# Which activation table a norm asks for ahead of its logarithm

## The chip, the cores and the metric

The kernel runs on one core of one Trainium2 chip. The metric is the device time of one execution in microseconds (us), given as the median over runs. Five engines work side by side and meet only at semaphores: TensorE (PE, with its weight loads as PEld), VectorE (DVE), ScalarE (ACT), GpSimd (POOL) and SyncE (SP). SP and POOL issue DMAs.

## What is computed

The reference chains two transformer-like blocks over 512 latent tokens and 256 context tokens, each token 1024 wide. Every norm in it is a root-mean-square norm:

```python
def rms_norm(x, g):
    xf = x.astype(F32)
    y = xf * lax.rsqrt(jnp.mean(xf * xf, axis=-1, keepdims=True) + NORM_EPS)
    return (y * g.astype(F32)).astype(x.dtype)
```

The first block is: norm, a wide projection, an RWKV branch and a state-space (SSM) branch, a merge of the two with a norm inside, a norm of the merged result, a norm ahead of the experts, and a 16-expert mixture whose result is normed again. The second block has two layers: windowed attention with normed queries and keys, then a gated linear recurrence (HGRN). A convolutional gated feed-forward part with a norm of its own follows each.

## The kernel before

The program is a row of stages, one behind the other. Each stage is one block with its own instruction stream on each engine. At a stage's end all engines meet at a barrier, so a stage begins when the slowest engine of the one before is through. In order: two small stages, `norm_chain` called "i" (norm and wide projection), `rwkv`, `ssm`, `merge_chain` called "mc", `moe` (tiles `ex_`), `norm_chain` called "q", `attention` (tiles `at_`), `ffn_chain` (tiles `f_`, 768 tokens), `hgrn`, and `ffn_chain` again (512 tokens).

Activations are kept with channels on the partitions: 8 tiles of 128 channels by 512 or 768 tokens. In the dense stages i, mc, q and the two f stages, weights stream in as units of 128 x 1024 or 128 x 1408. For every unit SP issues the load (L1882), ACT makes the high part (`hi_part`, L1887), DVE the low part (`lo_part`, L1892), and PE multiplies in three passes (`products`, L1903). A load waits until PE has used the unit that had its buffer, so weight traffic follows PE.

A norm over channels is done so. ACT squares the 8 (or 16) tiles, one by one. PE adds over the partitions by multiplying with a matrix of ones, either each square (L2238) or, where DVE has added them up (L2231), their sum and the last square (L2243, L2246; in the f stages L1999, L2002). ACT then takes the logarithm of the sums and, behind a drain, the exponential of minus half of it. That is 1/sqrt. DVE multiplies the tiles by it, ACT scales and shifts them, ACT and DVE split them into high and low part, and PE's next products start when the first tile is split. `RowNorm.root` (L2251, L2253) does this in stages i (one norm), mc (three: b, o, x) and q (two: d, x); `norm` in `ffn_chain` (L2044, L2046) does it twice in the first f stage and once in the second. These are nine norms:

```python
        act.activation(self.rstd, self.sums[:, 0:n], ACT.Ln, scale=1.0 / (self.count * P), bias=self.eps[:])
        act.drain()
        act.activation(self.rstd, self.rstd, ACT.Exp, scale=-0.5).then_inc(self.rooted, 1)
```

ACT evaluates a function from the table set that is loaded. Sets have names, and functions may be in several. A load is an instruction of ACT's stream (ACT_TABLE_LOAD in the profile). Some are asked for in the code by `preload_act_table_set`; the others are put in by the compile step where an activation needs a function that the set in force lacks, and the profile shows these under the activation's line. Each of the nine norms asks for the set `natural_log` ahead of its last square (L2222, L2036). The RWKV and HGRN stages ask for `natural_log_exp_and_others` ahead of their logarithms (L449, L507, L2864). The attention stage asks for nothing: for each of four groups of heads it takes logarithms (L1660, L1663) and an exponential (L1666) for the norm of queries and keys, and exponentials for the softmax (L1675, L1676); the norm of a group is slotted between the score tiles of the group before, on double-buffered tiles. Its other functions on ACT are squares and copies.

Of the kernel before, what the change touches and what calls it, by code (L numbers as in the profile page):

```python
# [1462 lines left out]
def attention(nc, qkv, sinks, gains, consts, o_out):  # L1463
# [12 lines left out]
    with Stage(nc) as ctx:  # L1476
# [75 lines left out]
        with nc.Block() as block:  # L1552
# [95 lines left out]
            def _(act):  # L1648
# [44 lines left out]

                act.wait_ge(S["eps_done"], 1)
                square(0)
                for s in STEPS:
                    if kind(s) == "pair" and len(turns(pair_of(s)[1])) > 1:
                        copy_turned(s)
                    if kind(s + 2) == "pair":
                        exponentials(s + 2)  # L1700
                        if slots[s + 2][2] == 1 and slots[s + 2][1] + 1 < GROUPS:
                            square(slots[s + 2][1] + 1)
                    elif kind(s + 2) in ("sums_q", "sums_k"):
                        logs(s + 2)
                    if kind(s - 1) == "pair":
                        outputs(s - 1)
# [202 lines left out]
def ffn_chain(nc, name, tokens, o_in, w_o, x_in, up, conv, down, x_out, gate_mod, first, second, tail=()):  # L1909
# [17 lines left out]
    with Stage(nc) as ctx:  # L1927
# [44 lines left out]
        with nc.Block() as block:  # L1972
            @block.sync
            def _(sp):
                w.load(sp, 0)
                for c in range(4):
                    k = slice(2 * c, 2 * c + 2)
                    sp.dma_start(o_raw[:, k], o_in[:, k, 0:tokens]).then_inc(in_loaded[c], 16)  # L1978
                    if c == 0:
                        w.load(sp, 1)  # L1980
                w.load(sp, 2)
                sp.dma_start(x[:], x_in[:, 0:tokens].rearrange("(k p) t -> p k t", p=P)).then_inc(loaded, 16)
                for n, m in enumerate((gate_mod, (tail and second["mod"]) or first["mod"])):
                    sp.dma_start(mod[:, n].rearrange("p k s -> p (k s)"), m[0]).then_inc(loaded, 16)  # L1984
                    sp.dma_start(bias[:, n], m[1]).then_inc(loaded, 16)
                sp.dma_start(gains[:, 0], first["gain"]).then_inc(loaded, 16)
                sp.dma_start(cpar[:], conv).then_inc(loaded, 16)
                sp.dma_start(ones[:], first["ones"]).then_inc(loaded, 16)
                if to_tail:
                    sp.dma_start(gains[:, 1], second["gain"]).then_inc(loaded, 16)  # L1990
                for u in range(3, len(units)):
                    w.load(sp, u)
# [39 lines left out]
            @block.scalar  # L2032
            def _(act):
                def square(p, c):
                    if c == KD - 1:
                        act.preload_act_table_set("natural_log")  # L2036
                    act.wait_ge(x_upd[p], c + 1)
                    if c >= 3:
                        act.wait_ge(sq_added[p], c - 2)
                    act.activation(sq[1 + (c - 1) % 2 if c else 0], x[:, c], ACT.Square).then_inc(sq_done[p], 1)  # L2040

                def norm(p, f):
                    act.wait_ge(sums_done[p], 1)
                    act.activation(rstd[:], sums[:, 0:tokens], ACT.Ln, scale=1.0 / D, bias=eps[:])  # L2044
                    act.drain()
                    act.activation(rstd[:], rstd[:], ACT.Exp, scale=-0.5).then_inc(rstd_done[p], 1)  # L2046
                    for k in range(KD):
                        act.wait_ge(scaled[p], k + 1)
                        for s, (a, b) in enumerate(spans):
                            act.activation(sq[k % 3][:, a:b], sq[k % 3][:, a:b], ACT.Identity, scale=fac[:, f, s, k:k + 1],  # L2050
                                           bias=mod[:, 0 if p == 0 else 1, (first, second)[p]["shift"] + k, s:s + 1])
                        act.drain()
                        act.copy(x_hi[:, k], sq[k % 3]).then_inc(shifted[p], 1)  # L2053

                w.hi_part(act, 0)
                for c in range(4):
                    act.wait_ge(in_loaded[c], 16)
                    k = slice(2 * c, 2 * c + 2)
                    act.copy(x_hi[:, k], o_raw[:, k]).then_inc(in_hi, 1)
                w.hi_part(act, 1)  # L2060
                act.wait_ge(loaded, total)
                act.wait_ge(mods_done, 1)
                for c in range(KD):
                    w.hi_part(act, c + 2)
                    square(0, c)
                norm(0, 1)
                act.wait_ge(pads, 1)
                for t in range(FT):
                    n = U0 + 2 * t
                    w.hi_part(act, n + 2)  # L2070
                    act.wait_ge(w.used, n + 1)
                    if t:
                        act.wait_ge(conv_done, t)
                    for s, (a, b) in enumerate(spans):
                        act.copy(gate[:, 1 + s + a:1 + s + b], acc[n % 3][:, a:b])
                    act.drain().then_inc(gate_done, 1)
                    act.wait_ge(conv_done, t + 1)
                    act.activation(sg[:, 0:out_w], conved[:, 0:out_w], ACT.Sigmoid).then_inc(sig_done, 1)
                    w.hi_part(act, n + 3)
                act.wait_ge(w.used, D0)  # L2080
                for k in range(FT):
                    act.wait_ge(value_done, k + 1)
                    act.copy(a_buf[:, k], ff[:, k]).then_inc(ff_hi, 1)
                for c in range(KD):
                    w.hi_part(act, D0 + 2 * c + 2)
                    w.hi_part(act, D0 + 2 * c + 3)
                    if to_tail:
                        square(1, c)
                if to_tail:
                    norm(1, 3)  # L2090
                for j, (dst, g, toks) in enumerate(outs):
                    w.hi_part(act, H0 + j + 2)
                    if j % 2 == 0:
                        act.wait_ge(w.used, H0 + j + 1)
                        if j >= 8:
                            act.wait_ge(t_stored[j // 2 % 4], 16 * (j // 8))
                        act.copy(ff[:, j % 8, 0:toks], acc[(D0 + KD + j) % 3][:, 0:toks]).then_inc(t_out[0], 1)
# [108 lines left out]
class RowNorm:  # L2206
# [12 lines left out]

    def square(self, act, k, src):  # L2220
        if k == self.count - 1:
            act.preload_act_table_set("natural_log")  # L2222
        if k >= 3:
            act.wait_ge(self.taken if self.on_pe else self.added, k - 2)
        act.activation(self.slot(k), src, ACT.Square).then_inc(self.squared, 1)
# [1246 lines left out]
```

## Time and profile before

| what | us |
|---|---|
| median of 3 runs | 5192.47 |
| lowest and highest run | 5180.45, 5203.10 |
| profiled execution, first to last instruction | 5216.1 |
| PE busy in it | 4445.1 |
| DVE busy | 2553.7 |
| ACT busy | 1587.3 |
| POOL busy | 544.8 |

The runs come with one device time each. Of the profiled execution the profile gives the span alone, and no other time of its own. It is a separate execution, and its span is longer than each of the three times. Busy time is what an engine spent in instructions. The idle time in brackets in a timeline row is that of the row's engine just before it, with what ended it.

### The profile page before, as it was taken

What the parts mean: (1) busy time and instruction counts of PE and PEld (TensorE: products, weight loads), DVE (VectorE), ACT (ScalarE), POOL (GpSimd) and SP (SyncE); (2) the same over time, 40 slices, a digit from 0 to 9 for tenths busy, and PEclk for the clock granted to TensorE, in tenths of its full rate; (3) what the DMA queues carried; (4) which work ended last, traced back from release to release, by engine and by line L of the source; (5) the groups of instructions that cost most, each with busy time, mean ns of one, the idle gap of its engine ahead of it and who ended that gap; (6) DMA issues with size and microseconds to landing.
All of it is one profiled execution on the core that took longest, in us unless ns stands there. A gap on an engine that the chain in (4) does not pass through costs nothing. (4 is left out here: it accounts for less than half of the span.)

```text
span 5216.1 us, 87974 instructions
## 1 busy us (share of the span) xinstructions
PE 4445.1 (85%) x38358; PEld 3430.0 (66%) x38358; DVE 2553.7 (49%) x3625; ACT 1587.3 (30%) x2492; POOL 544.8 (10%) x496
## 2 busy tenths in 40 slices
PE   7999968888887678786888786789999899687999
PEld 5888857777776456563222264467888787576787
DVE  4556666667775665542111224654443312575553
ACT  3222223333332453431000124433222211563332
POOL 0000021111110356000000002310000000000000
PEclk9999979999998789897999998889999999898999
DMA  6656710000000020422999731021122133112232
GB/s 243 228 192 216 273 59 22 15 14 14 14 6 31 25 69 17 167 84 99 420 421 421 291 103 36 18 100 53 61 65 71 62 112 123 67 60 79 85 100 94
DMA packets 165534, 604.11 MB, mean 116 GB/s; under 512 B 24032, under 2 KB 37216, under 8 KB 139808
## 3 DMA queue, kind: packets, MB, share of 16 engines
q1 hardware_dynamic: 151920, 538.72, 28.8%
q0 software_dynamic: 13232, 59.77, 2.9%
q8 instruction: 304, 4.98, 0.4%
q14 instruction: 78, 0.64, 0.0%
HBM read 526.97 MB, written 71.46 MB: 115 GB/s over the span
## 5 line engine op out<-in xcount | busy, mean ns | idle before, releaser
L1903 PE MATMUL f_acc<-f_a_lo,f_w_hi 128*128 128x512 f32 x4048 | 1037.0, 359 | 63.0 <-DVE f_a_lo L2125 29.0
L1903 PEld LDWEIGHTS f_acc<-f_a_lo,f_w_hi 128*128 128x128 f32 x4048 | 668.9, 190 | 189.0 <-issue 42.6
L1903 PE MATMUL f_acc<-f_a_lo,f_w_lo 128*128 128x512 f32 x2288 | 691.9, 358 | 0.0
L1892 DVE TENSOR_TENSOR f_w_lo<-f_w_raw,f_w_hi 128x1024 fp32r<-128x1024 f32 (+1 forms) x176 | 228.3, 1298 | 542.9 <-ACT f_w_hi L1887 542.9
L1903 PEld LDWEIGHTS f_acc<-f_a_lo,f_w_lo 128*128 128x128 f32 x2288 | 380.8, 190 | 66.2
L1887 ACT CAST f_w_hi<-f_w_raw 128x1024 fp32r<-128x1024 f32 (+1 forms) x176 | 194.7, 1106 | 613.8 <-DMA f_w_raw<-in_ffn_w_up 221.0
L1903 PE MATMUL i_acc<-i_x_hi,i_w_hi 128*128 128x512 f32 (+1 forms) x1024 | 308.4, 357 | 13.5 <-DVE i_x_lo L2680 10.0
L352 DVE COPY_PREDICATED rw_work<-rw_mask_x,rw_big 128x512 f32<-128x512 uint8 x288 | 238.7, 881 | 155.4 <-PE rw_big L642 150.2
L1903 PE MATMUL i_acc<-i_x_hi,i_w_lo 128*128 128x512 f32 (+1 forms) x1024 | 310.7, 359 | 0.0
L1903 PE MATMUL i_acc<-i_x_lo,i_w_hi 128*128 128x512 f32 (+1 forms) x1024 | 307.2, 356 | 0.0
L642 PE MATMUL rw_big<-rw_work,rw_halves 128*64 128x64 f32 x4608 | 260.8, 222 | 2.0 <-issue 1.9
L1324 PE MATMUL ex_big<-ex_w,ex_xe_now 128*64 128x512 f32 x1024 | 232.5, 608 | 25.2 <-DMA ex_w<-in_exp_w 25.0
L2525 DVE CUSTOM_DVE_ANT_0 i_sums<-i_mod_rows,i_mod_vec 128x1024 f32<-128x1024 f32 x192 | 236.7, 1233 | 24.1
L639 PE MATMUL rw_big<-rw_halves,rw_work 128*64 128x64 f32 x3840 | 233.7, 222 | 0.6 <-issue 0.5
L642 PEld LDWEIGHTS rw_big<-rw_work,rw_halves 128*64 128x64 f32 x4608 | 227.4, 138 | 2.8 <-issue 2.6
L1892 DVE TENSOR_TENSOR i_w_lo<-i_w_raw,i_w_hi 128x1024 fp32r<-128x1024 f32 x84 | 102.9, 1225 | 214.6 <-ACT i_w_hi L1887 214.5
L639 PEld LDWEIGHTS rw_big<-rw_halves,rw_work 128*64 128x64 f32 x3840 | 201.5, 138 | 1.4 <-issue 0.8
L1903 PEld LDWEIGHTS i_acc<-i_x_hi,i_w_hi 128*128 128x128 f32 x1024 | 170.0, 190 | 48.3 <-issue 9.0
L622 PE MATMUL rw_big<-rw_work,rw_mg 128*64 128x64 f32 x5376 | 189.5, 222 | 8.5 <-DVE rw_mg L348 7.0
L1432 DVE TENSOR_TENSOR ex_sg<-ex_sg,ex_big 128x512 f32<-128x512 f32 x16 | 11.0, 688 | 375.4 <-ACT ex_sg L1365 375.4
L1324 PEld LDWEIGHTS ex_big<-ex_w,ex_xe_now 128*64 128x64 f32 x1024 | 73.9, 140 | 180.7 <-issue 143.0
L1903 PEld LDWEIGHTS i_acc<-i_x_hi,i_w_lo 128*128 128x128 f32 x1024 | 169.2, 190 | 27.8
(518 smaller groups left out, 8083.6 us busy)
## 6 DMA issues: line engine op xcount, KB each, us to landing
ex_w<-in_exp_w SPq DMA_DIRECT2D x192, 1024.0 KB, 16.6
i_mod_rows<-in_ada_rows SPq DMA_DIRECT2D x128, 512.0 KB, 4.7
f_w_raw<-in_ffn_w_up SPq DMA_DIRECT2D x88, 512.0 KB, 3.5
i_w_raw<-in_w_in_both SPq DMA_DIRECT2D x44, 512.0 KB, 3.6
f_w_raw<-in_ffn_w_down SPq DMA_DIRECT2D x32, 704.0 KB, 4.1
i_w_raw<-in_w_in_lat SPq DMA_DIRECT2D x40, 512.0 KB, 4.5
pt<-i_stage POOLq DMA_DIRECT2D x22, 768.0 KB, 6.0
f_w_raw<-in_hgrn_w_both SPq DMA_DIRECT2D x24, 512.0 KB, 3.6
```

The source lines that it names most:

```text
L352: return dve.copy_predicated(out, mask, data)
L622: last = pe.matmul(in_halves(T_BANK[n % 2], q, m, lv), mg[:, slot(BA, d, c, h), m[0]:m[1]], work_ap(xs_at + ((d * 6 + c) * 2 + h) * CH + ( ...
L639: pe.matmul(in_halves(X_BANK[n % 2], q, m, lv), work_ap(x_at + m[0], [[1, 64]]), t1_ap(n % 2, t_at + (d << lv), split(lv)), start=True, st ...
L642: last = pe.matmul(in_halves(XT_BANK[n % 2], q, m, lv), t1_ap(n % 2, t_at + m[0], [[1, 64]]), work_ap(x_at + ((1 - d) << lv), split(lv)), ...
L1324: last = pe.matmul(big[64 * half:64 * half + 64, 2 * par + m, :], xe_now[par][:, kh * KH + k], w13[kh][:, m, half, k], start=(kh == 0 and ...
L1432: dve.tensor_tensor(sg[:], sg[:], big[:, 2 * par, :], ALU.mult)
L1887: act.copy(self.view(self.w_hi, u), self.view(self.w_raw, u)).then_inc(self.hi_done, 1)
L1892: dve.tensor_tensor(self.view(self.w_lo, u), self.view(self.w_raw, u), self.view(self.w_hi, u).bitcast(F32), ALU.subtract).then_inc(self.r ...
L1903: op = pe.matmul(acc[:, a:b], part[:, k], xs[:, k0 + k, a:b], start=(first and k == 0 and part is w_hi and xs is x_hi), stop=(last and k = ...
L2525: last = dve.tensor_tensor_reduce(self.junk[:], self.slot[b % self.SLOTS][:], self.vec[:, v], 1.0, 0.0, ALU.mult, ALU.add, self.res[:, b, ...
```

## The change

Both places that ask for a table set ahead of a norm's logarithm name another set. Nothing else is edited.

```diff
@@ -2033,7 +2033,7 @@
             def _(act):
                 def square(p, c):
                     if c == KD - 1:
-                        act.preload_act_table_set("natural_log")
+                        act.preload_act_table_set("natural_log_exp_and_others")
                     act.wait_ge(x_upd[p], c + 1)
                     if c >= 3:
                         act.wait_ge(sq_added[p], c - 2)
@@ -2219,7 +2219,7 @@
 
     def square(self, act, k, src):
         if k == self.count - 1:
-            act.preload_act_table_set("natural_log")
+            act.preload_act_table_set("natural_log_exp_and_others")
         if k >= 3:
             act.wait_ge(self.taken if self.on_pe else self.added, k - 2)
         act.activation(self.slot(k), src, ACT.Square).then_inc(self.squared, 1)
```

## Rows read from the trace of the kernel before

**Rows 1.** Page of the profile: busy times by engine, and granted TensorE clock by slice.
```profile
PE 4445.1 (85%) x38358; PEld 3430.0 (66%) x38358; DVE 2553.7 (49%) x3625; ACT 1587.3 (30%) x2492; POOL 544.8 (10%) x496
...
PEclk9999979999998789897999998889999999898999
```

**Rows 2.** Groups of ACT's instructions by line: table loads (busy, mean ns | idle before).
```profile
L449 ACT ACT_TABLE_LOAD x8 | 10.3, 1283 | 0.1
...
L2222 ACT ACT_TABLE_LOAD x6 | 7.7, 1283 | 7.0 <-DVE mc_yb_raw L2461 4.8 <-DVE mc_x L2468 1.6 <-DVE q_x L2705 0.6
L2253 ACT ACT_TABLE_LOAD x6 | 7.7, 1283 | 0.3
...
L1660 ACT ACT_TABLE_LOAD x4 | 5.1, 1283 | 0.1
L1666 ACT ACT_TABLE_LOAD x4 | 5.1, 1283 | 0.3
...
L2046 ACT ACT_TABLE_LOAD x3 | 3.8, 1283 | 0.2
```

**Rows 3.** Lines L2253 and L2046: who waited for them (us, times).
```profile
  DVE mc_yb_raw L2472: 6.6, 1
...
  DVE mc_yb_raw L2405: 2.2, 1
...
  DVE f_gate L2118: 18.6, 3
```

**Rows 4.** Timeline, second norm of stage q (start us, us, engine, line, what).
```profile
3000.25 0.90 ACT L2251 ACTIVATE q_rstd<-q_sums,q_eps 128x768 f32<-128x768 f32 x1 [0.71 <-PE q_sums L2238]
3001.21 1.28 ACT L2253 ACT_TABLE_LOAD   x1
3002.50 0.84 ACT L2253 ACTIVATE q_rstd<-q_rstd 128x768 f32<-128x768 f32 x1
...
3007.71 0.98 PE L1903 MATMUL q_acc<-q_x_hi,q_w_hi 128*128 128x512 f32 x2 [7.50 <-DVE q_x_lo L2680]
```

**Rows 5.** Timeline of ACT, end of the RWKV stage and start of the SSM stage.
```profile
1655.65 1.28 ACT L507 ACT_TABLE_LOAD   x1
...
1670.68 0.69 ACT L434 ACTIVATE rw_yq<-rw_big,rw_tiny 128x512 f32<-128x512 f32 x1 [1.22 <-PE rw_big L544]
1671.43 0.63 ACT L436 ACTIVATE rw_yq<-rw_yq 128x512 f32<-128x512 f32 x1
...
1690.15 0.93 ACT L982 ACTIVATE ss_xtok<-ss_xtok,ss_one 64x768 f32<-64x768 f32 x1
```

**Rows 6.** Timeline of DVE and PE behind the first norm of stage mc.
```profile
2172.00 3.10 DVE L2405 TENSOR_TENSOR mc_yb_raw<-mc_yb_raw,mc_rstd 128x512 f32<-128x512 f32 x5 [2.20 <-ACT mc_rstd L2253]
...
2188.26 0.50 PE L1903 MATMUL mc_acc<-mc_yb_hi,mc_w_hi 128*128 128x512 f32 x1 [2.00 <-DVE mc_w_lo L1892]
```

**Rows 7.** Timeline of ACT in the attention stage, heads' first group.
```profile
3139.04 1.54 ACT L1660 ACTIVATE at_rstd<-at_big,at_eps 128x1536 f32<-128x1536 f32 x1 [3.22 <-PE at_big L1749]
...
3142.18 1.28 ACT L1666 ACT_TABLE_LOAD   x1
```

**Rows 8.** Timeline of ACT and DVE in the attention stage, second group.
```profile
3180.91 0.59 ACT L1683 COPY at_pt<-at_big 128x512 f32<-128x512 f32 x1 [1.16 <-PE at_big L1818]
...
3186.41 0.69 ACT L1675 ACTIVATE at_p<-at_big,at_st 128x512 f32<-128x512 f32 x1
...
3185.72 0.16 DVE L1610 TENSOR_TENSOR at_st<-at_st,at_sink 128x2 f32<-128x2 f32 x1
```

**Rows 9.** Timeline of ACT, third norm of stage mc.
```profile
2341.38 1.28 ACT L2222 ACT_TABLE_LOAD   x1 [1.57 <-DVE mc_x L2468]
```

**Rows 10.** TensorE by stretches: us, PE busy, granted clock, DMA share, GB/s.
```profile
3546.00:3551.00 5.00, 5.00 (x16) 0.52 0.00 0
...
3125.00:3450.00 325.00, 232.75 (x1568) 0.84 0.10 30
```

## The prediction, made before the changed kernel had been timed

> **What bounds the kernel now.** I read the page first. PE is busy 85% of the span [rows 1], so the kernel is mostly a matmul stream, and its other 15% are the places where PE waits for a serial chain of small steps. A norm is such a chain. Next I read ACT's table loads by line: 1283 ns each, whatever set is asked for [rows 2]. The lines of the exponential then say who waits for a norm: DVE, in all nine cases, for 2.2 to 6.6 us each (the f stages' three waits are 18.6 together; the first and the last by size of the six under L2253 stand there) [rows 3]. The timeline of one norm shows why a load between logarithm and exponential counts: nothing else runs on ACT, DVE waits for the exponential, and PE stands for 7.50 us until the first tile is scaled and split [rows 4].
>
> **The change, part by part.**
>
> *The load between logarithm and exponential.* Nine of them now stand under L2253 and L2046 [rows 2]. The logarithm ends at 3001.15, the exponential starts at 3002.50: 1.35 us [rows 4]. Where the combined set is in force, the log ends at 1671.37 and the exponential starts at 1671.43, 0.06 us, with no load between [rows 5]. The difference, 1.29, is the load's own 1.283. So the drain between the two costs next to nothing, before and after, and I take 1.283 for each load that goes.
>
> The Trainium skill, page "ScalarE: Activation LUTs", section "What ACT_TABLE_LOAD costs", puts a switch at 1283 ns for the load and about 1380 ns for a drain, 2.66 us together. The first part agrees with the trace; the second is not seen in it, and at 2.66 the sum below would be about 28 in place of 14.
>
> *Which of the nine lie on the path.* In stages i and q and the three f norms PE's restart hangs on the exponential through DVE and ACT; nothing else is late there. In mc the norms o and x come after the stage's last product, one after the other, and the stage's end hangs on them. The remaining one, norm b of mc, looks hidden, since PE has products of the first projection left. But DVE is not free: it waits 2.20 us for this exponential, then works without a pause, and PE later waits 2.00 us for a low part that stands behind that work in DVE's queue [rows 6]. A start 1.28 earlier fits into those 2.20 and 2.00. I count all nine: 9 x 1.283 = 11.5 us. If b were hidden after all it would be 10.3. Each shift carries to its stage's end, because weight loads follow PE's use of the buffers and every stage ends in a barrier.
>
> *Loads in the attention stage, which the diff does not mention.* It has eight, four under L1660 and four under L1666 [rows 2]. They are there because the set in force on entry, from q's last exponential, lacks the logarithm, and the logarithm's set lacks the exponential. With the change q leaves the combined set in force. Does the compile step see that across stages? In the trace it does: the RWKV stage asks for the combined set at L507, and the SSM stage, a stage later, takes a logarithm at L982 with no load ahead of it [rows 5]. Between q's last norm and L1660 there are only copies, squares and scalings. So I expect all eight to go. Their worth:
> - First L1660: ACT waits 3.22 us for PE after it, so it is hidden: 0.
> - First L1666: it stands in the stage's opening chain (log, exponential, DVE, PE, DVE, first scores), with nothing beside it [rows 7]: 1.3.
> - The other three L1660: after the logarithm ACT idles 1.16 us anyway until PE has turned a tile [rows 8]. An earlier logarithm makes that idle time longer: 0. The three groups repeat one pattern.
> - The other three L1666: the next softmax exponential starts at 3186.41, while its maxima were through at 3185.88 (3185.72 + 0.16) [rows 8]. Without the load it starts some 0.5 earlier, and then DVE's maxima set the time: 3 x 0.5 = 1.5.
>
> Together 2.8. From below the stage gives 0, if the loads stay; from above seven loads, 7 x 1.283 = 9.0, if ACT were the limit all through, which its idle time speaks against. I take 2.8, as the rows of both engines are there.
>
> *The asked-for loads.* Nine are asked for now and nine after, at the same places, of a set that loads in the same 1283 ns (L449's is the combined one) [rows 2]. Four of them would now find their set already in force: norm x of mc and norm x of q, each right behind another norm, the first f norm, behind attention, and the last, behind HGRN. I expect them to be issued all the same, since they are written instructions and no row shows one left out. Cost 0. The first two stand on the path (ACT waits 1.57 for DVE, then loads, then squares [rows 9]); the other two are asked for while ACT waits for PE's products.
>
> *The sum:* 11.5 + 1.3 + 1.5 = 14.3 us. The profiled span of 5216.1 would become 5201.8. That span lies 24 above the median of the runs, which I take as the base: 5192.5 - 14.3 = 5178.2, or 0.27% less. About 0.5%, 26 us, is what a measurement here can tell from no change; the three runs alone spread over 23.
>
> **The rivals.**
> - *The attention loads stay* (0.12). For it: the SSM logarithm is one case, behind a load that was asked for directly ahead. The Trainium skill, page "ScalarE activation tables: per-element evaluation and per-set limits", section "Table sets in the compiler and the runtime", has the loads placed per block, greedily for the longest run, and by that rule a new stage would start afresh and keep them. Against it: by that rule L982 would have a load of its own in the trace, and it has none. Time: 5192.5 - 11.5 = 5181.
> - *Asked-for loads that are not needed vanish too* (0.10). Then two on the path go with them, 2 x 1.283 = 2.6: 5175.6. Nothing in the rows shows either way; the worked-out sum moves little.
> - *The attention stage gives back all its ACT time* (0.04): 9.0 in place of 2.8, 5172.
> - *A load costs more than its row* (0.05). If each load on the path held up its engine for as long again (a wait to empty that the next chain feels elsewhere), ten loads would give 12.8 more: 5165. The 1.35 and 0.06 us of rows 4 and 5 leave no room for it.
> - *The change does nothing* (0.03): the compile step puts the exponential's own set ahead of it even so. Then 5192.5. Against it is the pair at 1670.68 and 1671.43 [rows 5].
> - *Slower, by TensorE's clock* (0.06). While PE stands in a norm its granted clock falls to half, 1.2 GHz, and after a restart it stays there for some us: 3546 to 3551 ran at 0.52 with PE busy throughout [rows 10]. If the restarts, which now come 1.3 us earlier, sat worse against the moment at which the clock rises, one such stretch more at each of the five restarts costs 2.4 x 5 = 12, and the attention stage, whose clock goes up and down (0.84 over 325 us, 233 of them busy [rows 10]), would lose 233 x 0.05 / 0.84 = 14 if its mean fell by 0.05. Together 26, against 14.3 gained: 5204. It decides from 14.3 us lost. Against it: the pauses get shorter, not longer, and a moved phase helps as often as it hurts.
>
> **How the numbers follow.** The forecast as worked out gets 0.60, the rest as given. The likeliest time is 5178. All cases but the clock's lie between 5165 and 5193, and the spread of runs adds some us at either end; I give 5163 to 5196. More than 0.5% faster means under 5166.5: the case of the dearer load, and a little of the others by spread, 0.07. More than 0.5% slower means over 5218.4, which only a clock loss twice as large as the one above would give: 0.03. Within 0.5%: 0.90.
>
> **What the changed kernel's profile would show.** No ACT_TABLE_LOAD under L2253, L2046, L1660 and L1666, so 17 loads fewer; nine still under L2222 and L2036. Log and exponential 0.06 to 0.07 apart in all nine norms; PE's wait of 7.50 at 3007.71 unchanged in kind but 1.3 shorter counted from the logarithm's end; PE's wait behind norm b down from 2.00. In attention, the first scores 1.3 earlier in the stage and the softmax exponential behind L1666 starting on its maxima. The forecast is wrong if the eight attention loads remain, if a load appears under a later line (a function that only the old sets held), if norm b's gain is lost in a later wait, or if the granted clock moves the span by more than the loads do.

## The result, and the profile after

| | before | after |
|---|---|---|
| median of 22 runs each, us | 5202.88 (5180.45 to 5215.38) | 5189.85 (5176.92 to 5214.62) |
| ratio of the runs | | 0.9979, 95% interval 0.9969 to 0.9989 |
| span of the profiled execution, us | 5216.1 | 5192.1 |
| mean granted TensorE clock in it | 0.927 | 0.932 |

By the ratio the kernel is 0.21% faster, with an interval of 6 to 16 us; the medians are 13.0 us apart. The second series of runs says the same: 5192.89 against 5203.25, 0.9981 [0.9969, 0.9993] (brackets hold the 95% interval from here on). The range of 5163 to 5196 holds the measured time, and a gain of 14.3 us lies inside the interval. But the likeliest time, 5178, is 11.7 us too low: the kernel before, in 22 runs, is 10.4 us above the three-run median from which I had subtracted.

The page of the changed kernel, to be held against [rows 1]:

```profile
PE 4425.9 (85%) x38358; PEld 3422.5 (66%) x38358; DVE 2555.3 (49%) x3625; ACT 1565.3 (30%) x2475; POOL 546.5 (11%) x496
...
PEclk9999979999998689897999997899999999898999
```

ACT has 17 instructions fewer (2492 to 2475) and 22.0 us less busy time; 17 x 1.283 is 21.8. PE and DVE have as many as before. PE's busy time fell by 19.2 us with the same 38358 products, which no shorter wait explains; the last section returns to it.

The groups of ACT's loads by line, the same view as [rows 2]:

```profile
L449 ACT ACT_TABLE_LOAD x8 | 10.3, 1283 | 0.1
...
L2222 ACT ACT_TABLE_LOAD x6 | 7.7, 1283 | 7.0 <-DVE mc_yb_raw L2461 4.8 <-DVE mc_x L2468 1.6 <-DVE q_x L2705 0.6
...
L2036 ACT ACT_TABLE_LOAD x3 | 3.8, 1283 | 0.1
```

L2253, L2046, L1660 and L1666 have none any more: nine and eight, as forecast, the attention stage's included. Nine asked-for loads are left. The Trainium skill, page "ScalarE activation tables: per-element evaluation and per-set limits", section "Table sets in the compiler and the runtime", has the loads placed block by block. If a stage is taken as such a block, as the prediction's rival did, the trace speaks against it: here the set left in force by stage q served the attention stage, a stage further on.

ACT's timeline at the second norm of stage q, and PE's, which answer to [rows 4]:

```profile
2989.55 1.28 ACT L2222 ACT_TABLE_LOAD   x1 [0.57 <-DVE q_x L2705]
2990.84 0.84 ACT L2225 ACTIVATE q_sq<-q_x 128x768 f32<-128x768 f32 x1
...
2993.33 0.90 ACT L2251 ACTIVATE q_rstd<-q_sums,q_eps 128x768 f32<-128x768 f32 x1 [0.71 <-PE q_sums L2238]
2994.30 0.84 ACT L2253 ACTIVATE q_rstd<-q_rstd 128x768 f32<-128x768 f32 x1
```

```profile
2991.74 1.56 PE L2238 MATMUL q_sums<-q_sq,q_ones 128*128 128x512 f32 x4 [0.65 <-ACT q_sq L2225]
2999.51 0.98 PE L1903 MATMUL q_acc<-q_x_hi,q_w_hi 128*128 128x512 f32 x2 [6.21 <-DVE q_x_lo L2680]
```

Log and exponential are 0.07 us apart where they were 1.35, and PE's wait fell from 7.50 to 6.21: 1.29 us, the load's own length.

DVE and PE behind the first norm of stage mc, against [rows 6]:

```profile
2170.35 3.10 DVE L2405 TENSOR_TENSOR mc_yb_raw<-mc_yb_raw,mc_rstd 128x512 f32<-128x512 f32 x5 [1.74 <-ACT mc_rstd L2253]
```

```profile
2186.61 0.50 PE L1903 MATMUL mc_acc<-mc_yb_hi,mc_w_hi 128*128 128x512 f32 x1 [1.36 <-DVE mc_w_lo L1892]
```

DVE starts 1.65 us earlier, of which 0.26 are the stage's own earlier start (2109.99 against 2110.25). PE's wait fell only from 2.00 to 1.36, but the product behind it also starts 1.65 us earlier (2188.26 to 2186.61), so the whole load has come through to PE here.

The attention stage, ACT's timeline of the first group, against [rows 7]:

```profile
3131.17 1.54 ACT L1660 ACTIVATE at_rstd<-at_big,at_eps 128x1536 f32<-128x1536 f32 x1 [5.39 <-PE at_big L1749]
3132.97 0.90 ACT L1663 ACTIVATE at_rstd<-at_big,at_eps 128x768 f32<-128x768 f32 x1 [0.27 <-PE at_big L1754]
3133.77 0.47 ACT L1664 COPY at_vt<-at_big 128x384 f32<-128x384 f32 x1
3134.33 2.12 ACT L1666 ACTIVATE at_rstd<-at_rstd 128x2304 f32<-128x2304 f32 x1
```

The logarithm waits for PE as before, so its load was hidden: the wait reads 5.39 where it read 3.22. From the log's start to the exponential's it is now 3.16 us, where it was 4.4; the load between them is gone. The stage's first softmax exponential (L1675) started 23.2 us behind that log before (3162.2) and 21.9 behind it now (3153.1), so the opening chain did get 1.2 us shorter.

The second group, against [rows 8]:

```profile
3172.74 2.12 ACT L1666 ACTIVATE at_rstd<-at_rstd 128x2304 f32<-128x2304 f32 x1
...
3175.93 0.69 ACT L1675 ACTIVATE at_p<-at_big,at_st 128x512 f32<-128x512 f32 x1 [0.70 <-DVEq L1611]
```

```profile
3175.70 0.16 DVE L1610 TENSOR_TENSOR at_st<-at_st,at_sink 128x2 f32<-128x2 f32 x1
```

The softmax exponential now starts 0.07 us behind its maxima, as forecast. Whether the stage gained by it is another matter, which the experiments take up.

Stage by stage (my subtraction of one barrier's time from the next, in single profiled executions; "norm loads" are those between logarithm and exponential of the nine norms):

| kernel | norm loads | loads in attention | i | mc | q | attention | f, first layer |
|---|---|---|---|---|---|---|---|
| before | 9 | 8 | 638.8 | 249.7 | 158.0 | 327.4 | 983.1 |
| before, second profile | 9 | 8 | 639.5 | 249.9 | 157.4 | 323.1 | 974.5 |
| after | 0 | 0 | 634.9 | 245.2 | 153.4 | 322.9 | 973.7 |
| after, second profile | 0 | 0 | 629.4 | 245.2 | 153.0 | 321.7 | 966.1 |

Only mc (4.5 less) and q (4 to 5 less) move clearly between kernels and are steady within one. Their three and two loads would be 3.8 and 2.6. Over all profiles, those of the experiments included, q takes 156.1 to 158.0 us with its two loads and 152.5 to 155.1 without, so part of its 4 to 5 is scatter. In i and the first f stage a kernel differs from itself by up to 5.5 and 8.6 us, as much as it differs from the other.

### The profile page after: what moved, and what is told of

It reads as the page before. It is cut to its first block and busy times, and to the rows that moved or that the text cites. A ratio compares the mean times of both kernels' runs of the same rounds, so it can differ in the third digit from the quotient of the medians.

```text
span 5192.1 us, 87957 instructions
## 1 busy us (share of the span) xinstructions
PE 4425.9 (85%) x38358; PEld 3422.5 (66%) x38358; DVE 2555.3 (49%) x3625; ACT 1565.3 (30%) x2475; POOL 546.5 (11%) x496
```

## The experiments

Ratios are to the kernel before, timed on the same chip; the changed kernel's, to which they are then compared, is 0.9980, the mean of its two series. Where two ratios are compared, the error given is that of both intervals together.

**Repeats of both kernels.** after_again is the second series above. The kernel before took 5206.31 us in one execution more, span 5204.5.

**The attention part alone** (the norms keep their old set):

```
@@ attention stage, ACT, ahead of its first square
+                act.preload_act_table_set("natural_log_exp_and_others")
```

> The kernel before, with one load of the combined set asked for at the attention stage's start, where ScalarE waits for a transfer; the eight loads of that stage go, the nine in the norms stay. Chain theory: 2.8 us less (1.3 in the opening, 0.5 for each of three groups), the attention stage 327.4 to about 324.6 us. ScalarE-bound rival: 9.0 less. If they are all hidden: 0 to 1.3.

Measured: 5205.44 us, 1.0009 [0.9997, 1.0020]. The eight loads are gone: one load in force at the start of the stage serves all four groups. The time shows no gain; 2.8 us (0.9995) lies just outside the interval. The attention stage of its profile took 321.6 us, where 324.6 had been expected; that is 5.8 less than in the first profile of the kernel before, but 1.5 less than in its second.

**The norms alone** (the changed kernel, the eight attention loads put back by hand):

```
@@ L1658, ahead of the wait and the logarithm
+                        act.preload_act_table_set("natural_log")
@@ L1665, ahead of the exponential
+                    act.preload_act_table_set("exp_and_others")
```

> The changed kernel with the attention stage's eight loads put back by hand where they stood; the nine in the norms stay away. Chain theory: 11.5 us less than before, so 2.8 more than the changed kernel. If norm b of stage mc is hidden: 10.3 less. The attention stage as long as before, 327 us.

Measured: 5194.64 us, 0.9984 [0.9975, 0.9993]: all of the gain, within the error. ACT's timeline of this kernel shows the load back in the opening chain:

```profile
3128.34 0.47 ACT L1665 COPY at_vt<-at_big 128x384 f32<-128x384 f32 x1
3128.88 1.28 ACT L1667 ACT_TABLE_LOAD   x1
3130.17 2.12 ACT L1668 ACTIVATE at_rstd<-at_rstd 128x2304 f32<-128x2304 f32 x1
```

Its attention stage took 321.7 us, where 327 had been expected, and no more than that of the changed kernel (322.9, 321.7).

**More loads at one place.** Three kernels ask for four in a row: between log and exponential of the nine norms (e3), ahead of attention's exponentials (e4), ahead of its logarithms (e5).

```
+    for _ in range(4):
+        act.preload_act_table_set("natural_log_exp_and_others")
```

> The changed kernel with four loads of the same set between logarithm and exponential in all nine norms: 36 loads, 46.2 us of ScalarE. Chain theory: all of it lies on the path, 46 us more than the changed kernel, about 32 more than the kernel before (ratio 1.006). If a load cost as much again as its row: 92 more than the changed kernel. If norm b is hidden, 41. If the clock takes a share with every longer pause, clearly more than 46.

> The changed kernel with four loads ahead of the exponential of the query and key norm in each of the four groups of the attention stage: 16 loads, 20.5 us of ScalarE. Chain theory: the first group's four in full, 5.1; in the others a first load costs 0.5 and each further one up to its full 1.28, so 3 x (0.5 + 3 x 1.28) = 13.0; together 18 more than the changed kernel, attention stage from 323 to 341 us. If these loads are hidden behind VectorE: 5 to 7.

> The changed kernel with four loads ahead of the query logarithm in each of the four groups: 16 loads, 20.5 us of ScalarE. Chain theory: ScalarE waits in the first group for about 4.5 us and in the others for 2.4 without any load, so about 0.6 in the first and 5.1 - 2.4 = 2.7 in each of three others, together 9 more than the changed kernel. One load in each, as in the kernel before, then costs 0. If ScalarE bounds the stage: 16 to 20 more.

None of them ran what it was written for. The four became one, as the lines of e3 show:

```profile
L2256 ACT ACT_TABLE_LOAD x6 | 7.7, 1283 | 0.3
...
L2047 ACT ACT_TABLE_LOAD x3 | 3.8, 1283 | 0.2
```

So the expectations for four do not apply, and the runs test one load each. e3 is then the reverse of the norms' part: exactly the nine loads put back, none in attention. It took 5205.14 us, 1.0004 [0.9989, 1.0019]: the whole gain is gone, 12 us with an error of about 9, against 9 x 1.283 = 11.5. Its mc stage took 249.5 and its q stage 157.3, as before the change. e4, one load ahead of each of attention's exponentials, took 5200.66 us, 0.9988 [0.9976, 0.9999], which is 0.0008 or 4 us above the changed kernel's ratio, with an error of about 8; the loads' whole length is 5.1. It settles nothing. e5, one ahead of each group's logarithms, took 5194.74 us, 0.9980 [0.9966, 0.9995]. It shows no loss, but its error of about 9 us is larger than the 5.1 of its loads too.

**Loads that cannot merge.** A copy of one column and a drain stand between them: four such units in each of the nine norms (e9), or ahead of each of attention's four exponentials (e10).

```
+    for _ in range(4):
+        act.preload_act_table_set("natural_log_exp_and_others")
+        act.copy(self.rstd[:, 0:1], self.rstd[:, 0:1])
+        act.drain()
```

> The changed kernel with four units of load, one-column copy and drain between logarithm and exponential in all nine norms; the copy keeps the loads from being merged, as four loads in a row were. A unit should be 1.283 + about 0.25 us, 36 of them some 55 us. Chain theory with all nine on the path: 55 more than the changed kernel, ratio to the kernel before about 1.008; norm b of mc in full as well, so stage mc about 18 longer than 245. Rival, part of a norm's delay is taken up again behind it: under 45.

> The changed kernel with the same four units ahead of the attention stage's four exponentials (L1666): 16 units, some 25 us. Chain theory: the first four in full, 6; in each of the other groups a first unit costs 0.5 and the other three in full, 3 x 5 = 15; attention stage 343 in place of 322. Rival, the stage takes them up (as one load a group seemed to cost nothing): under 12, stage under 334.

ACT's timeline of e9 in stage i gives the unit's length, 1.54 us from load to load:

```profile
58.65 0.90 ACT L2255 ACTIVATE i_rstd<-i_sums,i_eps 128x768 f32<-128x768 f32 x1 [1.17 <-PE i_sums L2242]
59.61 1.28 ACT L2258 ACT_TABLE_LOAD   x1
60.90 0.19 ACT L2259 COPY i_rstd<-i_rstd 128x1 f32<-128x1 f32 x1
61.15 1.28 ACT L2258 ACT_TABLE_LOAD   x1
62.44 0.19 ACT L2259 COPY i_rstd<-i_rstd 128x1 f32<-128x1 f32 x1
62.69 1.28 ACT L2258 ACT_TABLE_LOAD   x1
...
64.22 1.28 ACT L2258 ACT_TABLE_LOAD   x1
```

Measured in e9: 5249.03 us, 1.0091 [1.0067, 1.0116]. That is 0.0111 over the changed kernel's ratio, 58 us with an error of about 13, where 36 units are 36 x 1.537 = 55.3: the delay comes through in full. It decides norm b of mc: the stage took 264.2 us against 245.2, 19.0 more, for 3 norms x 4 x 1.537 = 18.4; without b it would be 12.3. It also speaks against a dearer load: twice the row would be 46 us more. These units load the set that is already in force. For switches between two sets the change itself stands: it took away nine on the path and gained 6 to 16 us. The Trainium skill, page "ScalarE: Activation LUTs", section "What ACT_TABLE_LOAD costs", gives a switch to a different set 2.66 us; nine of those would be 23.9, so the measurement disagrees.

Measured in e10: 5219.58 us, 1.0036 [1.0022, 1.0050], 0.0056 over the changed kernel or 29 us with an error of about 8, for 16 units that are 24.6 us together. Its attention stage took 350.3 us, 28 more. Expected were 21: no part of the delay was taken up. The views of L1666 and its counterpart give the four exponentials' first and last start: 3134.3 and 3323.5 in the changed kernel, 189.2 apart; 3147.6 and 3357.2 in e10, 209.6 apart. The three groups behind the first are 6.8 us longer each, so every group pays for a delay of 6.15 us ahead of its exponential. With single loads the same distance is 192.4 in the kernel before (3143.5 to 3335.9), but 189.2 in its second profile and in e4, and 188.6 in e2 (3130.2 to 3318.8). Without these loads it runs from 188.7 (e8, e11) to 192.9 (e7). So three of four profiles with the loads are no longer than the changed kernel, and the first profile of the kernel before, from which the forecast was read, is matched by one without them. Why four units cost more than their length and one load nothing that can be seen stays open.

**The asked-for loads.** e7 leaves out the four whose set is already in force. e8 leaves them out and asks for four of the other five at a norm's first square in place of its last; the fifth, of the second norm in the first f stage, stays where it was.

```
@@ Norm (e7; in e8 the condition is "k == 0 and not self.loaded")
+        self.loaded = name in ("mc_x", "q_x")
-        if k == self.count - 1:
+        if k == self.count - 1 and not self.loaded:
@@ f stages, both
-                    if c == KD - 1:
+                    if c == KD - 1 and p:
```

> The changed kernel without the four asked-for loads whose set is in force already; the others stay ahead of the last square. Chain theory: norm x of mc and norm x of q have them on the path, 2.6 us less than the changed kernel; the two in front of the first f norms stand in a wait for TensorE and give 0. Rival: 5.1 if all four count, 0 if ScalarE has slack there.

> The changed kernel, with the asked-for load moved from the last square of a norm to its first, where ScalarE waits for data, and left out where the combined set is in force already (norm x of mc, norm x of q, the f norms behind attention and HGRN). Chain theory: five of these loads (i, o and x of mc, d and x of q) stand between the last value and the last square, so 5 x 1.283 = 6.4 us less than the changed kernel, 20.7 less than the kernel before. Clock theory: half of that or less. It should beat both.

Measured: e7 5195.17 us, 0.9979 [0.9965, 0.9994]; e8 5193.32, 0.9984 [0.9974, 0.9993]. Neither gains on the changed kernel. e8 had been expected 6.4 us below it and lies 2 above, with an error of about 6; the 2.6 expected of e7 lie well inside its error of 9. The traces say more: stage mc took 245.2 us in e7 and 245.0 in e8, against 245.2 with the loads. Why is seen at norm x of mc. PE's timeline of the changed kernel:

```profile
2338.79 2.07 PE L2243 MATMUL mc_sums<-mc_sq,mc_ones 128*128 128x512 f32 x2 [17.81 <-DVE mc_sq L2231]
2340.66 1.82 PE L2246 MATMUL mc_sums<-mc_sq,mc_ones 128*128 128x512 f32 x2
```

and ACT's beside it:

```profile
2337.98 1.28 ACT L2222 ACT_TABLE_LOAD   x1 [1.57 <-DVE mc_x L2468]
2339.27 0.63 ACT L2225 ACTIVATE mc_sq<-mc_x 128x512 f32<-128x512 f32 x1
```

and PE's of e7, without the load:

```profile
2336.99 2.08 PE L2244 MATMUL mc_sums<-mc_sq,mc_ones 128*128 128x512 f32 x2 [17.81 <-DVE mc_sq L2232]
2338.86 1.83 PE L2247 MATMUL mc_sums<-mc_sq,mc_ones 128*128 128x512 f32 x2
```

The last square is done at 2339.90 in spite of the load, but PE is at the first column sums until 2340.66. Without the load the second pair starts after the same 1.87 us. The load runs beside PE's work on the squares before the last. At norm x of q the traces differ: from the first norm's log to the second's 17.11 us became 16.20 in e7, but stayed 17.11 in e8, which leaves the same load out. The stage took 153.0 in e7, 153.4 and 153.0 in the changed kernel.

**Does the clock after a norm matter?** e11 keeps PE at work while it waits: 24 small products of the ones matrix behind the column sums of the norms of i, q and the f stages.

```
+                for _ in range(24):
+                    pe.matmul(acc[0][:, 0:CH], ones[:], ones[:], start=True, stop=True)
```

> The changed kernel with 24 small products of the ones matrix (128 columns each, results overwritten by the next product, about 5 us at full clock) behind the column sums of the norms of stages i, q and f, so that TensorE does not stand while ScalarE and VectorE work. Clock theory: the granted clock stays up and each of five restarts gains up to 2.4 us, 12 together, ratio about 0.996. Chain theory: the first 48 products behind a norm take 16 us at either clock, since they wait for ScalarE and VectorE tile by tile; no change, 0.998.

Measured: 5197.88 us, 0.9990 [0.9975, 1.0005], no gain; the 12 us of the clock theory are excluded. The windows of the first 16 us behind norm i say why. The changed kernel, then e11 (length; PE busy, products; granted clock; DMA share; GB/s):

```profile
60.13:76.13 16.00, 12.42 (x48) 0.83 0.14 54
```

```profile
65.39:81.39 16.00, 11.74 (x48) 0.89 0.13 50
```

The clock is higher, PE is busy for less, and 48 products start in 16 us in both. PE is not the bound there; its waits in this stretch end on the tiles that ACT and DVE scale and split. In the last f stage, where PE waits 4.56 us, the small products (5.52 us in stage i) are longer than the wait, which may cost 1 us.

## Why the prediction was right or wrong, point by point

- **Nine loads between logarithm and exponential, 11.5 us: right.** Putting just them back costs 12 us, with an error of 9 (e3), and 36 units in their place cost 58 for 55.3 (e9). Norm b of mc counts, as argued from DVE's queue: PE's wait behind it is only 0.64 us shorter, but the product behind the wait starts 1.65 earlier, and e9's stage mc has room for all three norms.
- **A load costs its row and no more: right.** The rival in which a load costs twice its row (5165) is refuted by e9, where it would give about 101 us in place of 58; e3 alone, at 12 with an error of 9, comes close to excluding the 23 that it would give there. The change itself, with 6 to 16 us, leaves no room for the 27 of that rival.
- **The attention stage's eight loads vanish too: right; "Together 2.8": too large, or at least not found.** e1 alone gives nothing (1.0009, lower end 0.9997), and e2 with the loads loses nothing. The logarithms' loads at 0 fit e5, which can't tell 0 from 5. Of the exponentials' part the opening chain's 1.3 show in the trace (1.2). The step that the runs don't bear out is 3 x 0.5 in the later groups: the softmax exponential does start on its maxima now, yet the distance over those groups is 189.2 in the changed kernel and 188.6 to 192.4 in four profiles with the loads. The stage's own length varies by more than the term (321.6 in e1 to 326.6 in e7, both without the loads), so a part of 2.8 may exist unseen. The interval of e1 allows 1.6.
- **Asked-for loads are kept: right. "The first two stand on the path": wrong.** I read ACT's queue alone: it waits for DVE, loads, squares. In stage mc the load is hidden. The column sums of the squares before the last still run on PE then, at a granted clock of 0.52 (window 2338.80 to 2342.40 of the changed kernel), and they end later. For norm x of q e7 and e8 disagree, and neither stage got shorter. Since these loads stay in the changed kernel, the step did not enter the sum; it made the rival of 5175.6 wrong by its 2.6.
- **The base: wrong, and the largest error.** "The median of the runs, which I take as the base" rested on three runs. In 22 the median is 5202.88, 10.4 higher, and the three later series of the kernel before (5203.25, 5204.26, 5201.58) agree with the 22. The change to 5178 would have been 24.9 us from there, almost twice the measured 13.0. Of the 11.7 us between forecast and measurement 10.4 are the base and 1.3 are the sum, 14.3 against 13.0: from 5202.88 it gives 5188.6, and 5189.85 was measured. That the range to 5196 held all the same is owed to the room left for spread, not to the working. The profiled span, 5216.1, might have warned that three runs were low; I noted the distance of 24 and made nothing of it.
- **What a measurement can tell: too pessimistic.** I took 0.5%; 22 runs of each told 0.2% from nothing (0.9969 to 0.9989). In the terms of my three classes the outcome is "within 0.5%", to which I gave 0.90.
- **Slower by TensorE's clock: did not happen.** The mean granted clock of the profiles went up, and e11 shows that a lower clock behind norm i costs nothing. Stage mc in the last section shows the same behind norm b.
- **By the profile alone one would have said 24 us.** 5216.1 to 5192.1 is twice what the runs show. About 9 of it are in mc and q, which the loads explain but for a few us; the rest lies in i, in attention and in the first f stage, where one kernel differs from itself by as much.

## What to carry to other kernels

In this kernel a table load between two dependent functions, on a chain for which PE stands, was worth its own 1.283 us, within the error of the runs. A load beside which another engine still worked for the same chain was worth nothing (norm x of mc). To know which it is, read the queue of the engine that waits, not only that of the loader. When a set changes, count the loads of the stages that follow as well. For a gain of 0.2%, take the base from some twenty runs, not from three, and never compare one profile with another: with the same code the span differed by 17 us (5192.1 and 5174.7).

## What the runs showed of the hardware

**Loads in a row are merged, loads that repeat are not.** Four asked for back to back became one instruction (e3), while with a copy between them all stayed (e9), although the set was in force already.

**The same stream of products has two paces at full clock.** The i stage's first 400 us are products of 512 and 256 columns in turn. Windows of PE (length; busy, products; granted clock; DMA share; GB/s) in the changed kernel:

```profile
150.00:200.00 50.00, 50.00 (x285) 1.00 0.71 246
200.00:250.00 50.00, 50.00 (x285) 1.00 0.55 194
...
500.00:550.00 50.00, 50.00 (x223) 1.00 0.73 232
```

and in its second profile, the same program:

```profile
150.00:200.00 50.00, 50.00 (x291) 1.00 0.71 253
200.00:250.00 50.00, 50.00 (x290) 1.00 0.55 195
...
500.00:550.00 50.00, 50.00 (x222) 1.00 0.72 232
```

285 products or 290 in 50 us, 1.8% apart, at a granted clock of 1.00, with DMA alike; over 400 us that is 7 us, and the stage took 634.9 against 629.4. Where only 512-column products run (the third row) there is one pace. Both profiles of the kernel before, and e1, e3, e4, e5, e8 and e10, show 285 in this stretch; e2, e7, e9 and e11 show 290. The first f stage has three such stretches, and within one execution they can differ. There the first stretch ran at 285 in the first profile of the kernel before and at 290 in its second, with the same loads:

```profile
3651.50:3701.50 50.00, 50.00 (x285) 1.00 0.21 64
```

```profile
3650.30:3700.30 50.00, 50.00 (x291) 1.00 0.21 64
```

The changed kernel ran it at 290 both times. In stage i the four profiles with the nine norm loads as in the kernel before (it twice, e1, e3) are all at 285, the ten others five at either pace; in this stretch of the f stage two of those four are at 290. Whether the change shifts the odds is open, as is what draws the pace; 14 profiles don't settle it. If it did, some us of the 13 would be the pace's. The stretches add up to about 1000 us, so by my estimate the pace can make 18 of the 35 to 38 us between the fastest and slowest run of one kernel; the runs without a profile don't show theirs.

**PE's busy time can fall without a gain.** Of the 19.2 us that it fell, 8.2 are in the first f stage, where the first stretch of some 300 us went from 285 to 290 (some 5 us). In mc, q and attention it fell by 3.6, 3.2 and 3.6, while their mean granted clock rose from 0.87 to 0.90, 0.90 to 0.92 and 0.83 to 0.85. In mc the place is the 8 us behind norm b. The kernel before, then the changed one, from the product behind PE's wait on:

```profile
2188.20:2196.20 8.00, 6.69 (x17) 0.57 0.22 73
```

```profile
2186.60:2194.60 8.00, 5.43 (x21) 1.00 0.26 93
```

In the kernel before PE waited 2.00 us and then ran at about half clock; in the changed kernel it waited 1.36 and stayed at full clock. The products at the stretch's start are 1.65 us apart and those behind its end (2197.32 and 2195.67) 1.65 as well, so the half clock only filled time in which PE would have waited.
